# Attention steps reordered on two engines, compressed scores as fp32 products, semaphores cleared in the next stage

### Which function is being tuned?

```python
s_c = jnp.einsum("bqgrd,bcgd->bgrqc", qb, k_cmp)
p_c = masked_softmax(s_c, cmp_end[None, :] <= t[:, None])
o_c = jnp.einsum("bgrqc,bcgd->bqgrd", p_c.astype(v_cmp.dtype), v_cmp)
...
return gb[..., 0:1] * o_c + gb[..., 1:2] * o_s + gb[..., 2:3] * o_w
```

### Which lines change?

Three things. The semaphores of a stage are cleared by GpSimd inside the next stage's block (the last one's inside the final block). The transposed compressed keys are kept as one fp32 tile in place of a high and a low part, and the compressed scores are two fp32 products (query high part, query low part) for each tile in place of three. In the attention, weight chunks 13 and 14 are split elsewhere (`next_split(10)`, `next_split(11)`), and the copies of turned tiles stand ahead of other work in most steps.

```diff
-    def clear(self):
...
-        with self.nc.Block() as block:
-            @block.gpsimd
-            def _(pool):
-                for a, b in zip(first, last):
-                    pool.sem_clear(range(a, b + 1))
+        return [range(a, b + 1) for a, b in zip(first, last)]
+
+    def clear(self, pool):
+        for r in self.runs():
+            pool.sem_clear(r)
...
# TensorE, compressed scores
-                            mm = mm3(pe, out, [t[:, n, c * P:(c + 1) * P] for t in qT],
-                                     [t[:, 2 * a:2 * a + 2] for t in kcmpT], False, n == 2 * HPG - 1)
+                            for t in qT:
+                                mm = pe.matmul(out, t[:, n, c * P:(c + 1) * P].bitcast(F32), kcmpT[:, 2 * a:2 * a + 2],
+                                               start=False, stop=(n == 2 * HPG - 1 and t is qT[1]))
# ScalarE, steps
             for s in range(ITEMS + 2):
-                if s < ITEMS:
...
-                            a.activation(pb[...], scores_bank(s, g2)[:, b, 0:nk], ACT.Exp, ...)
-                if s == 1:
-                    next_split(11)
+                if s == X1_STEP:
+                    take_turned_p(0)
+                    take_turned_q(1)
+                exponentials(s)
...
-                if s >= 2:
...
-                    a.copy(ptb[:, i % 2, 0, 0:n], M.ps[:, T0, 0:n]).then_inc(S["pt_act"], 1)
-                if s == X1_STEP:
-                    take_turned_q(1)
+                if s > X1_STEP:
+                    take_turned_p(s - 2)
+            next_split(11)
# VectorE, ahead of the steps
             next_split(9)
-            for g2 in range(2):
...
-                v.scalar_tensor_tensor(cut[1], ...).then_inc(S["kcmp_lo"], 1)
             take_turned_q(0)
             take_q(1, 5)
+            next_split(10)
             q_ms(1)
# VectorE, steps
             for s in range(1, ITEMS + 4):
                 if s < ITEMS:
                     highest(s)
-                if s == 1:
-                    next_split(10)
+                extra = s in (X2_STEP, X3_STEP, KC0_STEP, KC1_STEP, X4_STEP)
+                if not extra:
+                    take_turned_p(s - 2)
                 if s == X1_STEP:
                     take_turned_q(1)
-                    next_split(11)
                 if s == X2_STEP + 2:
                     compressed_scale()
+                if s == ITEMS + 3:
+                    next_split(11)
                 if 0 <= s - 4:
                     combine(s - 4)
...
-                if 0 <= s - 2 < ITEMS:
...
-                    v.tensor_copy(ptb[:, i % 2, 1, 0:n], M.ps[:, T0 + 1, 0:n]).then_inc(S["pt_dve"], 1)
+                if extra:
+                    take_turned_p(s - 2)
# each stage's block
+        @block.gpsimd
+        def _(pool):
+            old.clear(pool)
# build
-        def phase(f, *args):
-            with ExitStack() as c:
-                own = Sems(nc, c)
-                f(nc, M, T, own, *args)
-                own.clear()
+        def phase(i, f, *args):
+            sems = Sems(nc, stages[i])
+            f(nc, M, T, sems, own[0], *args)
+            if i > 0:
+                stages[i - 1].close()
+            own[0] = sems
```

More of the change, by code:

```diff
@@ L49, in __call__, with runs @@
         return s
-    def clear(self):
+    def runs(self):
         nums = sorted(s.num for s in self.taken)
@@ L122, in att_area @@
         self.kT = [sb("kT_hi", [P, 2, 2, SEQ], F32R), sb("kT_lo", [P, 2, 2, SEQ], F32R)]
-        self.kcmpT = [sb("kcmpT_hi", [P, GROUPS, CPAD], F32R), sb("kcmpT_lo", [P, GROUPS, CPAD], F32R)]
+        self.kcmpT = sb("kcmpT", [P, GROUPS, CPAD])
     def moe_area(self, nc, ctx, tag):
@@ L311, in conv_bank, with conv_phase @@
     return 2 + i
-def conv_phase(nc, M, T, sem, st):
+def conv_phase(nc, M, T, sem, old, st):
     U = M.at(0, KC, TAPS - 1 + SEQ)
@@ L938, in store, with moe_phase @@
     sp.dma_start(out[0][0, c * P:(c + 1) * P, :], M.h[:, c]).then_inc(out[1], 16)
-def moe_phase(nc, M, T, sem, layer, st, base, again, out):
+def moe_phase(nc, M, T, sem, old, layer, st, base, again, out):
     t = f"m{layer}"
@@ L1232, in item, with att_phase @@
     return TC - 1 - i // (2 * HPG), (i // HPG) % 2, i % HPG
-def att_phase(nc, M, T, sem, st):
+def att_phase(nc, M, T, sem, old, st):
     kcvc, kk, val = M.at(KCVC, TC, 2, 256), M.at(KK, TC, 2, 256), M.at(VAL, TC, 2, GROUPS, DH + 1)
@@ L1251, in att_phase @@
              "kT_turned", "kT_hi", "kT_lo", "q_sq", "q_ms", "q_sd", "qn", "qT_turned", "qT_hi", "qT_lo", "hid_mm",
-             "hidk", "hidv", "kc_mm", "vc_mm", "vcbd", "kc_sq", "kc_ms", "kc_sd", "kcn", "kcT2", "kcmp_hi", "kcmp_lo",
+             "hidk", "hidv", "kc_mm", "vc_mm", "vcbd", "kc_sq", "kc_ms", "kc_sd", "kcn", "kcT2", "kcmp",
              "gate_mm", "gate_raw", "gate_turned", "gate_exp", "gates", "chain", "s_mm", "max", "exp", "t_mm", "pt_act",
@@ L1295, in _ @@
             g.memset(hidv, 0.0).then_inc(S["clear"], 1)
-            for x in kcmpT:
-                g.memset(x[:].bitcast(F32), 0.0).then_inc(S["clear"], 1)
+            g.memset(kcmpT[:], 0.0).then_inc(S["clear"], 1)
+            old.clear(pool)
             pool.wait_ge(S["kcvc"], 2)
@@ L1411, in scores @@
                 elif i == 1:
-                    pe.wait_ge(S["kcmp_lo"], 2)
+                    pe.wait_ge(S["kcmp"], 2)
                     pe.wait_ge(S["gate_raw"], 1)
@@ L1669, in _ @@
             act.wait_ge(S["kcT2"], 1)
-            act.wait_ge(S["clear"], 3)
+            act.wait_ge(S["clear"], 2)
             for g2 in range(2):
                 hs = slice(DH * g2, DH * (g2 + 1))
-                a.activation(kcmpT[0][hs].rearrange("p (a b) n -> p a b n", b=2)[:, :, g2, 0:NCMP],
+                a.activation(kcmpT[hs].rearrange("p (a b) n -> p a b n", b=2)[:, :, g2, 0:NCMP],
                              M.ps[hs, 2, 0:60].rearrange("p (a b n) -> p a b n", a=2, b=2)[:, :, g2], ACT.Copy,
-                             scale=M.cols2[hs, 32:33]).then_inc(S["kcmp_hi"], 1)
+                             scale=M.cols2[hs, 32:33]).then_inc(S["kcmp"], 1)
             act.wait_ge(S["chain"], 1)
@@ L1688, in _, with exponentials, take_turned_p @@
                              ).then_inc(S["gate_exp"], 1)
-            for s in range(ITEMS + 2):
-                if s < ITEMS:
[L1692 to L1695, removed]
-                    for g2 in range(2):
[L1697 to L1700, removed]
-                if s == 1:
-                    next_split(11)
+            def exponentials(i):
+                if i >= ITEMS:
+                    return
+                nk = P * (item(i)[0] + 1)
+                act.wait_ge(S["max"], i + 1)
+                if i >= 3:
+                    act.wait_ge(S["t_mm"], 2 * (i - 2))
+                for g2 in range(2):
+                    for b in range(2):
+                        x = 2 * g2 + b
+                        a.activation(pb[:, i % 3, g2, b * SEQ:b * SEQ + nk], scores_bank(i, g2)[:, b, 0:nk], ACT.Exp,
+                                     bias=nm[:, i, x:x + 1]).then_inc(S["exp"], 1)
+            def take_turned_p(i):
+                n = 2 * P * (item(i)[0] + 1)
+                act.wait_ge(S["t_mm"], 2 * i + 1)
+                if i >= 2:
+                    act.wait_ge(S["pv"], i - 1)
+                a.copy(ptb[:, i % 2, 0, 0:n], M.ps[:, T0, 0:n]).then_inc(S["pt_act"], 1)
+            for s in range(ITEMS + 2):
+                if s == X1_STEP:
+                    take_turned_p(0)
+                    take_turned_q(1)
+                exponentials(s)
                 if s == X2_STEP + 1:
@@ L1838, in _ @@
             dve.wait_ge(S["vc_mm"], 1)
-            dve.wait_ge(S["clear"], 4)
+            dve.wait_ge(S["clear"], 3)
             for r in range(HPG):
@@ L1907, in compressed_scale, with take_turned_p @@
                                 ).then_inc(S["c_scaled"], 1)
+            def take_turned_p(i):
+                if 0 <= i < ITEMS:
+                    n = 2 * P * (item(i)[0] + 1)
+                    dve.wait_ge(S["t_mm"], 2 * i + 2)
+                    if i >= 2:
+                        dve.wait_ge(S["pv"], i - 1)
+                    v.tensor_copy(ptb[:, i % 2, 1, 0:n], M.ps[:, T0 + 1, 0:n]).then_inc(S["pt_dve"], 1)
             highest(0)
@@ L1974, in build, with moe @@
         again, s_end = sem("reloaded"), sem("h_out")
-        def phase(f, *args):
-            with ExitStack() as c:
-                own = Sems(nc, c)
-                f(nc, M, T, own, *args)
-                own.clear()
-        def moe(layer, base, out=None):
+        stages = [ExitStack() for _ in range(4)]
+        own = [None]
+        def phase(i, f, *args):
[4 more added lines that the diff above has]
+            own[0] = sems
+        def moe(i, layer, base, out=None):
             with ExitStack() as c:
                 M.moe_area(nc, c, f"moe{layer}")
-                phase(moe_phase, layer, st, base, again, out)
+                phase(i, moe_phase, layer, st, base, again, out)
```

(12 more changed lines are left out.)

### Where does the old version spend its time?

How to read it: one execution, slowest core, us unless ns; L and a number is a source line. 1 busy time by engine, 2 the same in 40 slices (tenths; PEclk the granted TensorE clock), 3 DMA queues, 4 the chain that set the end, 5 groups by cost and what they waited for, 6 DMA issues and landing times. The chain is left out here.

```text
span 953.2 us, 12077 instructions
## 1 busy us (share of the span) xinstructions
PE 907.8 (95%) x4792; PEld 768.3 (81%) x4792; DVE 753.8 (79%) x844; ACT 601.8 (63%) x640; POOL 5.9 (1%) x25
## 2 busy tenths in 40 slices
PE   6999998999999999999899698899999999999997
PEld 5998888888888888887788497778888888888885
DVE  3899946889988898985866747756888988988984
ACT  4559354677777777774735624335677777777771
POOL 1000000000000000000000000000000000000000
PEclk7999997999999999999999969997999999999999
DMA  6952022599999999996484210022599999999971
GB/s 216 330 182 89 1 61 73 177 358 387 364 377 377 372 366 375 372 376 245 137 257 178 94 45 1 2 97 81 211 360 364 386 373 357 375 369 391 364 287 47
DMA packets 106225, 235.22 MB, mean 247 GB/s; under 512 B 6250, under 2 KB 15500, under 8 KB 106162
## 3 DMA queue, kind: packets, MB, share of 16 engines
q1 hardware_dynamic: 106048, 234.18, 68.7%
q10 hardware_dynamic: 114, 0.18, 0.1%
HBM read 232.25 MB, written 1.05 MB: 245 GB/s over the span
## 5 line engine op out<-in xcount | busy, mean ns | idle before, releaser
L214 DVE TENSOR_TENSOR lo<-raw,hi 128x2048 fp32r<-128x2048 f32 x218 | 498.9, 2290 | 89.3 <-ACT hi L208 85.8
L208 ACT CAST hi<-raw 128x2048 fp32r<-128x2048 f32 x218 | 417.2, 1915 | 174.1 <-PE ps L161 163.1
L159 PE MATMUL ps<-hi,moe_xg_hi 128*128 128x512 f32 x512 | 203.2, 397 | 1.9 <-PE ps L161 1.9
L161 PE MATMUL ps<-hi,moe_xg_lo 128*128 128x512 f32 x512 | 199.9, 390 | 0.0
L160 PE MATMUL ps<-lo,moe_xg_hi 128*128 128x512 f32 x512 | 199.4, 389 | 0.0
L159 PEld LDWEIGHTS ps<-hi,moe_xg_hi 128*128 128x128 f32 x512 | 96.2, 188 | 23.6 <-DVE moe_gu L920 4.2
L161 PEld LDWEIGHTS ps<-hi,moe_xg_lo 128*128 128x128 f32 x512 | 96.1, 188 | 20.6
L160 PEld LDWEIGHTS ps<-lo,moe_xg_hi 128*128 128x128 f32 x512 | 96.3, 188 | 19.0
L159 PE MATMUL ps<-hi,moe_gut_hi 128*128 128x512 f32 x256 | 99.6, 389 | 0.0
L160 PE MATMUL ps<-lo,moe_gut_hi 128*128 128x512 f32 x256 | 99.6, 389 | 0.0
L161 PE MATMUL ps<-hi,moe_gut_lo 128*128 128x512 f32 x256 | 99.6, 389 | 0.0
(11 more groups left out here) (315 smaller groups left out, 1154.3 us busy)
## 6 DMA issues: line engine op xcount, KB each, us to landing
raw<-in_moe_w SPq DMA_DIRECT2D x192, 1024.0 KB, 6.9
raw<-in_a_w_in SPq DMA_DIRECT2D x8, 1024.0 KB, 9.0
raw<-in_w_kv SPq DMA_DIRECT2D x6, 1024.0 KB, 6.1
raw<-in_a_w_out SPq DMA_DIRECT2D x4, 1024.0 KB, 7.7
raw<-in_b_w_in SPq DMA_DIRECT2D x4, 1024.0 KB, 5.4
raw<-in_b_w_out SPq DMA_DIRECT2D x4, 1024.0 KB, 5.6
h<-in_x SPq DMA_DIRECT2D x2, 512.0 KB, 7.9
out<-h SPq DMA_DIRECT2D x2, 512.0 KB, 3.7
```

The costliest lines, as they stand in the source:

```text
L159: pe.matmul(out, x[0], w[0], start=start, stop=False)
L161: return pe.matmul(out, x[1], w[0], start=False, stop=stop)
L208: self.nc.scalar.copy(self.M.hi[:, n % PARTS], self.M.raw[:, n % RAWS]).then_inc(self.hi, self.counted(n))
L214: eng.tensor_tensor(self.M.lo[:, x], self.M.raw[:, n % RAWS], self.M.hi[:, x], ALU.subtract).then_inc(self.lo, self.counted(n))
```

### How long did it take before?

| what | value |
|---|---|
| median of 3 runs | 953.77 us (952.36 to 955.27) |
| the profiled execution: its time, its span | 954.95 us, 953.2 us |
| mean granted TensorE clock | 0.967 |
| PE busy | 907.8 us (95%) |
| DVE busy | 753.8 us (79%) |
| ACT busy | 601.8 us (63%) |
| POOL busy | 5.9 us (1%) |
| the 16 steps of the attention | about 532 to 618 us of the span |

### Faster or slower?

New time over old: 0.9835, so faster.

| | before | after |
|---|---|---|
| median | 954.52 us (4 runs, 952.36 to 957.35) | 937.47 us (4 runs, 937.01 to 938.66) |
| ratio | | 0.9835, 95% interval 0.9805 to 0.9866 |
| span of the profiled execution | 953.2 us | 936.9 us |
| mean granted clock in it | 0.967 | 0.981 |
| PE, DVE, ACT busy | 907.8, 753.8, 601.8 us | 898.7, 753.1, 601.9 us |

The change takes 17.05 us off the median, 16.3 us off the profiled span. A later comparison on one chip, with five runs of it, gave 938.24 us against 953.31 us, ratio 0.9840 (0.9818 to 0.9862).

What follows compares the result with a forecast made beforehand. The prediction took TensorE to be held early in the attention stage by a ring through VectorE and ScalarE. Savings of 3.9 + 4.5 + 1.3 + 2.0 - 0.5 = 11.2 us gave 942.5 us, range 936 to 949 us.

Steps and rivals of the forecast that it cites:

- four terms for the attention stage: Attention stage: 3.9 us for the maximum, 4.5 us for the clock, 1.3 us for fp32 products, less 0.5 us at step 0.
- The late maximum: Early attention steps: without VectorE's 2.28 us split ahead of step 3's maximum, its exponentials start about 3.9 us earlier.
- The clock behind the gaps: Attention, behind TensorE's early gaps: 20 us at low clock lose 6.6 us; 4.5 us counted as saved.
- The fp32 products: Compressed scores: 32 fp32 products at 0.125 us take 4.0 us against about 5.3 us for the old 48, saving 1.3 us.
- The borders: Stage borders lose one barrier and the clearing: 0.5 us at each of three and at the end, 2.0 us saved.
- The delay of step 0: Attention start: one split ahead of the second queries' sum of squares delays step 0 by about 0.5 us.
- The way to a slower kernel: Later attention steps: clock stays low up to 615, 15 us or more against 7 us saved, about 962 us; slower: 0.03.

### Why was the prediction right in its direction, and where its steps missed?

The forecast was 942.5 us, with 936 to 949 us as the range; measured were 937.47 us against 954.52 us. The main cause is the new order of VectorE's and ScalarE's work in the first attention steps. Put alone into the kernel before, it gave 8.6 us (943.99 against 952.63 us); taken out of the changed kernel, it left 951.57 us, not told apart from the kernel before (ratio 0.9987, 0.9960 to 1.0014) and 14.1 us over the changed one. By the first steps: the exponentials of steps 2 and 5 stood 18.91 us apart and now stand 9.79 us apart.

The two figures for the order differ by 5.5 us. The profile of the changed kernel without the order is 4.9 us longer behind step 6 than the changed kernel's, with a clock of 0.50 from 580 to 590 us; why it fell there is not shown. The parts do not add up to the whole either: the order alone gave 8.6 us and the clearing alone 2.6 us, 11.2 us together, while the kernels with both and three-part products were 12.7 and 13.95 us faster than the kernel before (939.93 against 952.63 us, 939.36 against 953.31 us).

That the forecast lay only 5 us off is partly luck. Its four terms for the attention stage add up to 9.2 us, and the stage became 9.20 us shorter in the profile (a second profile of the changed kernel gives 6.96 us), but the terms missed in opposite directions, and the two expert stages, for which nothing was forecast, became 4.6 us shorter.

- **The late maximum, forecast at 3.9 us: right mechanism, larger.** The prediction held that VectorE's 2.28 us split of a weight chunk makes the maximum of step 3 late, and with it the exponentials. It put step 3's exponentials at about 545.8, some 4 us behind those of step 2 (541.62). But the scores of step 3 wait for the exponentials of step 1 only: in the kernel before TensorE began them at 539.91, and they lay ready while VectorE came to their maximum at 548.41. With the split gone the exponentials of step 3 follow those of step 2 by 2.08 us in place of 8.04 us: 5.96 us, counted from step 2. What mattered was not the split alone: with only the two splits moved the kernel took 947.68 us against 952.83 us, for TensorE then waited 1.91 us for a copy of a turned tile that stood behind the turned queries, and steps 3 to 5 took 10.80 us at a clock of 0.68 in place of 7.65 us at 1.00 with the whole new order alone. The new order also takes ScalarE's 1.92 us split away from just ahead of the exponentials of step 2; how much belongs to the split of either engine was not tried.
- **The clock behind the gaps, forecast at 4.5 us: about the right size, half of the cause wrong.** The prediction took 20 us of low clock as following from the gaps in TensorE's work. For steps 3 to 5 that holds: with 40 products whose results nobody reads put into TensorE's wait of 4.1 us, which left VectorE's late maximum as it was, those two steps took 8.11 us in place of 10.87 us, at 1.00 in place of 0.73. So 2.76 us of the 3.16 us that these steps got shorter are the clock's. The Trainium skill, "TensorE: Matmul & The Clock Gate", section "What's actually happening", says that the clock is set by how busy TensorE has been of late; in this stretch the trace agrees. The whole kernel took 950.69 us against 952.83 us, within the noise. The next stretch, from step 5 to step 6, with 14.40 us at 0.64, does not hold: with the gaps gone and the three-part products kept it still took 13.48 us at 0.63, and with fp32 products it took 12.36 us at 1.00 (12.43 us with the old order). There the low clock went with the kind of products, and the records show no gap ahead of it.
- **The fp32 products, forecast as 1.3 us faster: wrong sign at the same clock.** The change makes two fp32 products for each compressed tile in place of three products of rounded parts (the three-part products). The price of 0.125 us was read from value products at full clock, one for each record of the trace; but an fp32 product leaves two records. The 32 products take 7.2 us at full clock, not 4.0, and the 48 three-part ones 5.6 us with their masks. The Trainium skill, "FP8 and Floating Point Precision", section "TensorE Precision Notes", gives a full fp32 product four passes through the array; the trace shows two records, and not the passes. What the forecast lacked on the other side is that the clock was 0.50 to 0.61 over the 7.2 us behind the three-part products in all seven profiles with them, and 1.00 behind the fp32 ones in all three. With the order new, these about cancel: 938.24 us with fp32 and 939.36 us with three-part products on one chip, intervals overlapping. With the old order fp32 products and moved clearing gave 951.57 us, and the clearing alone 950.06 us, intervals overlapping too. The fp32 products are not shown to pay in the total.
- **The borders, 2.0 us: right in the sum, not in its parts.** The prediction took 0.5 us at each of three borders between stages (first residual sum of one to first transpose of the next) and 0.5 us at the end. The three became 2.25 us shorter, and the end of the kernel no shorter at all (6.8 us from the last stage's first residual sum to the end of the span before, 6.95 us after). The clearing moved alone gave 2.6 us (ratio 0.9973, 0.9953 to 0.9992).
- **The delay of step 0, 0.5 us: there, of unsure size.** With the split ahead of the second queries' sum of squares, the exponentials of step 0 come 1.06 us later after the start of the stage. Over all ten profiles they come 77.8 to 78.9 us behind the start with the split at its old place and 78.8 to 79.9 us with it at the new one.
- **What was left out: the clock elsewhere.** The two expert stages are 1.39 and 3.21 us shorter in the profiles, with the same work. Over 51 executions of the kernel before, the time falls by 6.9 us for each 0.01 of mean granted clock (959.66 us at 0.957, 949.02 us at 0.973). Mean clocks were 0.968 for it and 0.981 and 0.983 for the changed kernel in its two sets of runs; an estimate from these is 9 to 10 us of the 15 to 17 us by way of the clock, and the rest by waits and borders. Why the expert stages got part of it stays open: the second took 298.8 to 299.1 us in the six profiles with moved clearing and 299.3 to 302.1 us in the four without, and the first shows no such order (299.2 to 300.9 and 298.7 to 301.9 us).

The way to a slower kernel, a clock that stays low through the later steps, did not come: in the changed kernel the steps 3 to 6 run at 1.00, and 570 to 580 us, at 0.83, is the only later window of the steps under 1.00. It can occur: the kernel with only the clearing moved had 0.66 from 580 to 600 us in its profiled execution, and the changed kernel with the old order 0.50 from 580 to 590 us. Both have the old order of the steps.

### What carries over to other kernels?

Where two engines hand a ring of small tiles to TensorE, long work that nobody in the ring waits for (here 2.28 us splits) belongs ahead of the ring or behind it, and copies that TensorE waits for belong ahead of work that is needed later; moving only the splits gave 5.2 us against 8.6 us for both, a difference that the stretches of the trace show and the totals alone do not. Price a stretch at both clocks: work that costs more at a fixed clock, as the fp32 products do here, can still come out even if the clock holds behind it. Before a trace's row is taken as the price of one operation, count its records against the program's.

### What did the runs show of the hardware?

- TensorE's records had no gap in the compressed block with three-part products, and TensorE was busy throughout the 7.2 us behind it, yet the granted clock there was 0.50 to 0.61 in seven of seven profiles. Behind fp32 products on the same tiles it was 1.00 in three of three, though TensorE waited 0.86 us there in the changed kernel. What of the products decides that was not tried.
- An fp32 product of 128x128 by 128x64 left two records 0.11 us apart at full clock, 0.22 us for the product, twice the 0.11 us of one of the three products of parts.
- A block of one engine that only cleared semaphores cost 0.5 to 1.1 us at each border (3.34, 5.96 and 3.59 us with it, 2.79 to 2.80, 4.86 to 5.05 and 2.80 us without), and nothing at the end of the kernel, where it ran beside the output's last DMA.
